# Compression pages of a paged sparse-attention cache: four consecutive tokens to a partition, four pages to one transpose

**Profile.** One profiled execution on the slowest core, in us unless ns is written; L12 is line 12 of the kernel. 1 busy time (PEld: TensorE's weight loads), 2 busy tenths in 40 slices (PEclk: granted clock), 3 DMA queues, 4 the chain that ended last, 5 costly groups with the idle time before them and its releaser, 6 DMA issues.

```text
span 1450.6 us, 19691 instructions
## 1 busy us (share of the span) xinstructions
PE 1391.4 (96%) x7350; PEld 615.4 (42%) x7350; DVE 468.4 (32%) x1106; ACT 285.6 (20%) x609; POOL 104.9 (7%) x217
## 2 busy tenths in 40 slices
PE   7999999998999999999999999999999999999987
PEld 3446555766764454333333333333333333333322
DVE  1113475554645462133133122231331321212314
ACT  2003344444542211110101101101100101010002
POOL 1000121633410000000000000000000000000000
PEclk9999999999999989999999999999999999999999
DMA  7334684899887689999999999999999999999996
GB/s 266 116 116 169 236 186 146 282 318 279 307 272 227 275 321 427 428 428 429 429 428 429 428 428 429 429 428 429 428 429 429 428 429 427 429 429 428 429 428 252
DMA packets 75469, 509.47 MB, mean 351 GB/s; under 512 B 19066, under 2 KB 25698, under 8 KB 46082
## 3 DMA queue, kind: packets, MB, share of 16 engines
q1 hardware_dynamic: 61378, 477.88, 81.6%
q0 software_dynamic: 13184, 27.89, 6.2%
q10 hardware_dynamic: 864, 3.15, 0.7%
HBM read 502.29 MB, written 10.62 MB: 354 GB/s over the span
## 4 chain that ended last, share of the span: by engine, by line
PE 71%; DMA 20%; issue 3%; DVE 3%; SPq 2%; ACT 1%; POOL 0%; POOLq 0%; DVEq 0%; ACTq 0%
PE PS L1464 25%; PE PS L1494 11%; DMA arena<-in_w_gate_up 10%; PE PS L1438 6%; PE PS L355 5%; DMA arena<-in_w_down 4%; PE PS L2158 4%; PE PS L1430 4%; DMA arena<-in_cache_cmp_kv 2%; PE PS L1326 2%; PE PS L590 2%; PE PS L364 1%; PE PS L604 1%; DMA arena<-in_cache_diff_k 1%; PE PS L1481 1%
## 5 line engine op out<-in xcount | busy, mean ns | idle before, releaser
L1464 PE MATMUL PS<-arena 128*64 128x512 f32 x2048 | 458.6, 598 | 14.0 <-DMA arena<-in_w_gate_up 12.9
L1464 PEld LDWEIGHTS PS<-arena 128*64 128x64 f32 x2048 | 142.1, 137 | 297.0 <-issue 264.8
L1494 PE MATMUL PS<-arena 128*64 128x512 f32 x1024 | 226.9, 594 | 2.3 <-DMA arena<-in_w_down 2.2
L1920 DVE TENSOR_SCALAR arena<-PS 128x512 f32<-128x512 f32 x32 | 22.1, 692 | 451.1 <-PE PS L1473 450.1
L1494 PEld LDWEIGHTS PS<-arena 128*64 128x64 f32 x1024 | 71.7, 137 | 150.5 <-issue 144.3
L1438 PE MATMUL PS<-arena 128*128 128x512 f32 (+1 forms) x180 | 84.2, 608 | 0.0
L1430 PE MATMUL PS<-arena 128*128 128x512 f32 (+1 forms) x192 | 79.4, 617 | 4.5 <-ACT arena L1630 3.7
L355 PE MATMUL PS<-arena 128*128 128x512 f32 (+1 forms) x192 | 79.4, 575 | 2.6 <-DMA arena<-in_w_in 2.6
L1287 POOL COPY arena<-arena 96x64 bf16 (+1 forms) x34 | 8.1, 240 | 993.0 <-PE PS L1501 947.2
L1841 DVE TENSOR_TENSOR arena<-PS,arena 128x512 f32<-128x512 f32 x32 | 21.8, 688 | 163.9 <-PE PS L1446 161.2
L1615 ACT ACTIVATE arena<-arena 128x512 f32<-128x512 f32 x32 | 20.1, 630 | 272.2 <-DVE arena L1920 272.2
(11 more groups left out here) (291 smaller groups left out, 1276.2 us busy)
## 6 DMA issues: line engine op xcount, KB each, us to landing
arena<-in_w_gate_up SPq DMA_DIRECT2D x128, 2048.0 KB, 20.1
arena<-in_w_down SPq DMA_DIRECT2D x62, 2048.0 KB, 22.2
arena<-in_w_in SPq DMA_DIRECT2D x9, 2048.0 KB, 12.7
arena<-in_cache_diff_k SPq DMA_DIRECT2D x64, 256.0 KB, 6.4
arena<-in_cache_diff_v POOLq DMA_DIRECT2D x64, 256.0 KB, 5.2
arena<-in_cache_cmp_kv POOLq DMA_DIRECT2D x64, 128.0 KB, 5.0
arena<-in_cache_sel_kv SPq DMA_DIRECT2D x64, 128.0 KB, 6.8
arena<-in_w_out SPq DMA_DIRECT2D x1, 4096.0 KB, 14.1
```

Of the source, the lines that this page charges most:

```text
L1464: last = nc.tensor.matmul(bank(2 + role + 2 * u)[64 * h:64 * h + 64], hTm[:, k, BS * u:BS * u + BS], gu_w[:, k, D * role + 512 * h:D * rol ...
L1494: last = nc.tensor.matmul(bank(6 + u)[64 * h:64 * h + 64], aT[u][:, c % 4, 64 * (c // 4):64 * (c // 4) + 64], down_w[u][c // 4][:, c % 4, ...
L1920: st(V.tensor_scalar(g1, bank(2 + 2 * u), LIM, None, ALU.min), g1_ready)
```

**Starting point.**

| | before |
|---|---|
| runs | 1449.36, 1450.7, 1454.94 us |
| the profiled execution | 1452.34 us, of it 1450.6 us between its first and last instruction (the span) |
| TensorE busy | 1391.4 us (96%) |
| VectorE busy | 468.4 us (32%) |
| DMA | 509.47 MB, 351 GB/s over the span |

**Reference program.**

```python
def compressed_attend(q, kv_all, pos, pe, w1, w2):
    n_cmp = (tk - CMP_BLOCK) // CMP_STRIDE + 1        # blocks of 32 tokens, stride 16
    idx = starts[:, None] + jnp.arange(CMP_BLOCK)[None, :]
    blocks = kv_all[:, idx] + jnp.transpose(pe, (1, 0, 2))[:, :, None, :]
    flat = ...                                        # (b, n_cmp, 2, groups, 32 tokens * 64)
    hid = jax.nn.gelu(jnp.einsum('bncgf,cfh->bncgh', flat, w1))
    comp = jnp.einsum('bncgh,chd->bncgd', hid, w2)
```

**Patch.** The source of a page's load is cut differently: partition 4*(8r+n)+h holds tokens 16n+4r to 16n+4r+3 of page 4*quad+h. Four consecutive tokens, 4 KB, go to one partition, and the four pages of a quad interleave over the partitions (`in_runs`, which the other caches use already). So a page's load fills 32 partitions with 4 KB each, where it filled 128 with 1 KB each. The transpose then takes four pages at once: 512 columns in the loop in the place of 128, 1024 in the first sequence's turn in the place of 256. Waits on `cmp_turned` are for a quad and no longer for a page. `w1` is loaded by as many DMAs of the same size, from other rows, into a destination that is contiguous in each partition.

```diff
             for pg in these:
-                if b or not first:
-                    eng.wait_ge(cmp_turned, i * 16 + (8 * b - 7 + pg) if not first else pg + 1)
-                eng.dma_start(cmp_raw[:, pg],
-                              cmp_d[bass.ds(pages[pg], 1)].rearrange("a (k r) n -> (a r) k n", r=4)).then_inc(cmp_in[pg // 4], 16)
+                if pg % RUN == 0 and (b or not first):
+                    eng.wait_ge(cmp_turned, i * 4 + (2 * b - 1 + pg // RUN) if not first else pg // RUN + 1)
+                eng.dma_start(in_runs(cmp_raw, pg // RUN, pg % RUN),
+                              cmp_d[bass.ds(pages[pg], 1)].rearrange("a (n r k) f -> (a r) n k f", r=4, k=RUN)).then_inc(cmp_in[pg // RUN], 16)
...
-                pe.wait_ge(cmp_turned, i * 16 + 16)
+                pe.wait_ge(cmp_turned, i * 4 + 4)
...
+        def turn_quad(st, b, quad, cs, done):
+
+            m0, m1 = 4 * cs[0], 4 * cs[-1] + 4
+            out = cmpT[:, 8 * b + m0:8 * b + m1, :, 32 * quad:32 * quad + 32].rearrange("p m k (h n) -> p (m k) n h", h=RUN)
+            src = cmp_raw[:, RUN * quad:RUN * quad + RUN, 32 * m0:32 * m1].rearrange("p k (m d) -> p m k d", d=32)
+            st(nc.vector.transpose(out, src), done)
...
-            def turn_pages(i, b, cs=(0, 1), pages=range(NPAGE)):
-
-                for pg in pages:
-                    if pg % 4 == 0 or pg == pages[0]:
-                        dve.wait_ge(cmp_in[pg // 4], i * 128 + 64 * b + 64)
-                    m0, m1 = 4 * cs[0], 4 * cs[-1] + 4
-                    out = cmpT[:, 8 * b + m0:8 * b + m1, :, 8 * pg:8 * pg + 8].rearrange("p m r n -> p m n r")
-                    st(V.transpose(out, cmp_raw[:, pg, 32 * m0:32 * m1].rearrange("p (m d) -> p m d", d=32)),
-                       cmp_turned if 1 in cs else cmp_first if b and pg == NPAGE - 1 else None)
+            def turn_pages(i, b, cs):
+
+                for quad in range(2):
+                    dve.wait_ge(cmp_in[quad], i * 128 + 64 * b + 64)
+                    turn_quad(st, b, quad, cs, cmp_turned if 1 in cs else cmp_first if b and quad else None)
...
-                for r, e in ((r, e) for r in range(4) for e in range(2)):
-                    load(sp, "w1_quads", w1[32 * r:32 * r + 32, c].rearrange("p (s e) h -> p s e h", e=2)[:, :, e],
-                         io["w_cmp1"][0, c].rearrange("(s r e p) h -> r e p s h", r=4, e=2, p=32)[r, e])
+                for r, d in ((r, d) for r in range(4) for d in range(2)):
+                    load(sp, "w1_quads", w1[32 * r:32 * r + 32, c, 8 * d:8 * d + 8],
+                         io["w_cmp1"][0, c].rearrange("(d r m p) h -> d r p m h", d=2, r=4, p=32)[d, r])
```

More of the change, by code:

```diff
@@ L831, in build @@
         ACT_PER_TURN = {"l_out_act": 21, "l_gelu": 2, "l_exp": 4, "l_sq": 1, "l_root": 1, "l_act": 4}
-        DVE_PER_TURN = {"cmp_first": 1, "l_out_dve": 12, "cmp_turned": 16, "l_dve": 44, "l_nmx": 4, "l_pn": 1, "l_sum": 1, "l_osm": 1, "l_on": 1, "l_var": 1,
+        DVE_PER_TURN = {"cmp_first": 1, "l_out_dve": 12, "cmp_turned": 4, "l_dve": 32, "l_nmx": 4, "l_pn": 1, "l_sum": 1, "l_osm": 1, "l_on": 1, "l_var": 1,
                         "l_odn": 1}
+        def turn_quad(st, b, quad, cs, done):
[3 more added lines that the diff above has]
+            st(nc.vector.transpose(out, src), done)
         def first_pages(dve, st):
             dve.wait_ge(gate_full, 3)
[L838 to L842, removed]
-        def second_pages(dve, st):
[L846 to L851, removed]
+            for quad in range(2):
+                dve.wait_ge(cmp_in[quad], 64)
+                turn_quad(st, 0, quad, (0, 1), cmp_turned)
+        def second_pages(dve, st):
+            dve.wait_ge(cmp_in[0], 128)
+            turn_quad(st, 1, 0, (0, 1), cmp_turned)
+            dve.wait_ge(cmp_in[1], 128)
+            turn_quad(st, 1, 1, (1,), cmp_turned)
+            turn_quad(st, 1, 1, (0,), cmp_first)
         def act_attention(act, st):
```

**Forecast.** It took TensorE as the bound in the turns, with 11.5 us of waits to win, and full DMA engines from 560 us; 3.2 + 0.9 = 4.1 us gave 1446.6 us, own range 1444 to 1449, with rivals 1440.5 to 1453.5 us.

**After the run.** New time over old: 0.9946, so faster.

The changed kernel takes 1442.7 us (median of 12 runs, 1437.39 to 1446.34), the kernel before 1450.43 us in 12 runs beside it (1445.54 to 1454.94). The ratio is 0.9946, with a 95% interval of 0.9929 to 0.9962: 7.7 us faster. That is on the forecast's side and inside the range of 1440.5 to 1453.5 us that counts the rivals in, but outside the forecast's own 1444 to 1449 us and inside the 1440 to 1443 us of rival 2. It is nearly twice the 4.1 us, and by its median just past the 0.5% that it was to stay under (the interval holds 0.995). The profiled execution took 1438.28 us, 4.4 us under its median, with a span of 1436.6 us, so the 14 us between the two profiles overstate the change.

A forecast was written before the change was run, and what follows sets the result against it.

The forecast's parts named there:

- rival 2: In the turns, TensorE's 6.1 us of diff_k waits go, with the half clock they cause: 1440 to 1443 us, chance 0.13.
- The transposes: On VectorE, a 512-column transpose takes 0.87 us behind another, 1.01 us alone; a pair saves 0.14 us.
- rival 3: In turns 0 to 2, new transposes at half rate cost 10.1 us against 4.1 us won: 1456.7 us, chance 0.12.
- The loads' rate: Compression pages alone on the DMA engines move at 394 GB/s instead of 163, taking 1.9 us instead of 4.5.
- Rival 1: Compression page loads are not faster and VectorE waits as before: under 1 us won, 1450 us, chance 0.25.
- the path in the turns: TensorE's waits for win1 and before ps0 shrink in turns 0 to 2: 3.2 us of 3.3 us won.
- POOL's issue: On POOL, a compression page's issue falls from 688 to 532 ns; net 0.6 us sooner for the eighth page.
- The quad's wait: On POOL, a quad's first page waits until the whole quad is turned, so it starts 0.63 us later.
- The diff_k waits: TensorE's waits for diff_k pages fall 0.3 us in each of turns 1 to 3, 0.9 us of 6.1 us.
- the sum: Whole kernel: 3.2 + 0.9 = 4.1 us saved, median from 1450.7 to 1446.6 us, -0.3%.
- w1: The w1 loads, 16 DMAs of the same size with a cover of 45 us: 0 us change.

The follow-up runs named there:

- the second pair: The kernel before and the changed kernel, both unchanged, timed and profiled again: 1451.22 us (ratio 1.0011) and 1441.63 us (ratio 0.9952).
- the kernel with four waits: The changed kernel with four already satisfied waits behind each compression page's issue on POOL: 1447.7 us, ratio 0.9997 to the kernel before.

**Why the forecast was right in sign and range, short in size, and wrong in its split.**

**The transposes: right.** 0.87 us and 1.01 us forecast for one behind another and alone; the 24 in the loop take 1.05 us each in the mean, two behind one another take 1.90 to 1.98 us together. The rule of the Trainium skill (Vector Engine (DVE) Microarchitecture Reference, section 3.8), one element per cycle, by which the forecast estimated 0.53 us, is not borne out by these 1.05 us; neither did the new pattern run at half the rate, so rival 3 was false. With the old loads they won nothing, and without them the change kept all but 1.2 us.

**The loads' rate: the step that failed.** The forecast took "the upper, the row of the same form", 394 GB/s for diff_v. That row had 8 KB runs and 256 KB a page; the pages made 223. Rival 1 had named the reason against it: "The 0.73 MB of rows 7 went in packets of about 4.3 KB already", and the packets are the same after. Its argument for itself was stronger than it knew: the eight pages issued at 258.7 us, named as moving "without a sign of trouble", are these very pages, which land 10 to 12 us after their issue. The engines were full at 163 GB/s there, but pages of the old form were also moved at 120 GB/s (282.25 to 284.9 us) with less than half of them, so that row was not the price of the form. From that term came 2.6 of the 3.2 us of "the path in the turns". Measured in the first pair of profiles: the wait for win1 in turn 0 fell by 0.46 us (1.3 us in the second pair), the one before ps0 from 0.45 to 0.37 us, and turn 1's 0.23 us and turn 2's 0.21 us went, as forecast. By the sums of the two waits, 3.3 us became 2.3 in the first pair and 2.5 became 1.4 in the second: this term gave 1.0 to 1.1 us, not 3.2.

**POOL's issue: right in mechanism, a little small.** Net 0.6 us a turn was forecast from 532 ns an issue; it is 579 ns. The quad's wait, charged with 0.63 us, does start the first page 0.62 us later (2.25 against 1.63 us), but takes away the 1.06 us that pages three and four stood before; so in the second half of turn 0 POOL's order is 1.6 us shorter and diff_v goes out 1.0 us sooner by it. In the first half diff_v starts 0.8 us sooner.

**The diff_k waits: the term that was mis-sized.** 0.9 us were forecast, "half of POOL's gain" in each of three turns; it was 4.6 and 3.7 us in the two pairs of profiles, and the sum had nothing for the clock, which gave up to 3.4 and 5.1 us (0.98 and 0.97 of 200 us before, 1.00 after). Not all of that is diff_k's: of the two and three stretches at half clock in the profiles of before, one each stands behind a diff_k wait (at 350.4 and 346.5 us), the others behind the waits for diff_v (422.1 us), win1 (274.8 us) and w_br_diff (425.0 us). The argument against rival 2, that of 13 MB of a turn only 2 MB are compression pages, counted bytes; but POOL also issues the 4 MB of diff_v of a turn behind them, and those come sooner too and share the engines with SyncE's diff_k. That this is the way from POOL to diff_k is argued: no run moved diff_v alone. What the kernel with four waits shows is the two ends of it: nothing but POOL's time was changed, and the diff_k waits are 7.1 us. The forecast said that they would stay; it was for the most part rival 2, reached by POOL's queue and not by the engines' rate. The time lay between the two, since a wait of 2 us for w_br_diff stays behind and the one for win1 stays too. That the median fell into the range is in part luck: a term some 2 us too large stood beside one some 3 to 4 us too small and a clock that was left out.

**What stays open.** How much of the last 2 us belongs to the form of the loads. Whether the clock in the router's stage (0.94 and 0.96 in the profiles of before, 1.00 and 0.98 in those of the change) has anything to do with it; the other ten kernels' profiles have 0.96 or 0.98 there, with either form. Among 12 runs of the changed kernel alone, those of a mean clock of 0.995 or 0.996 took 1437.4 to 1438.3 us, and those of 0.990 to 0.994 took 1441.7 to 1446.3 us, so what the clock does from run to run is as large as the change. Open is also why the kernel with four waits had 7.1 us of diff_k waits and a clock of 1.00 in the turns: of the 19 single waits of 2 us or more in the turns of the 14 profiles, 12 came with a stretch at half clock and 7 did not.

**w1** cost nothing, as forecast: its last DMA is issued at 200.2 us, before at 200.1.

**What to carry to other kernels.**

Ask of a cheaper DMA first what its issue costs the engine that issues it, and what that engine's queue holds behind it: 0.1 us a page, 64 times, off the critical path, is enough to bring back TensorE's waits for another queue's loads and cost several us. Take the rate of a load form from a row with the same packets, not from one with the same access pattern: with equal packets it stayed between 154 and 238 GB/s, far from the 394 of larger ones, and one stretch with full engines is not the price of a form. And a wait that is removed by loading earlier can come back where the engines are shared: two orders were tried, one of them in both kernels, and each time the wait at win1 went, the waits for diff_k and diff_v together grew by 1.4 us or more, and the time did not fall.

**What the runs showed that was not expected.**

A DMA of 128 KB cost POOL 0.688 us to issue as 128 rows of 1 KB, 0.619 as 64 of 2 KB, 0.579 as 32 of 4 KB, while the queue's packets in a stretch with the same bytes were nearly the same (799 and 757). An already satisfied wait on POOL's queue costs some 0.035 to 0.05 us (5.17 - 4.67 us for 14 of them, 6.07 - 4.67 us for 28). And half-clock stretches of 3.4 or 6.8 us turn up in a stage where TensorE is 94% busy, with single waits of 1.8 to 4.3 us, at places that change from execution to execution (in 8 of the 14 profiles); the runs of one kernel order themselves by their mean clock (above).
